# Later and denser preparation of the next head pair, a square root with a reciprocal, and edge copies on VectorE, in a two-block model kernel

## The edit

The front starts 26 steps into the round, not 22, and most of its inner `yield`s are taken out, so that what took 18 steps takes 11. The inverse root of the keys' norms becomes Sqrt on ScalarE and a reciprocal on VectorE, in place of Ln and Exp(-0.5 x) on ScalarE. Two copies of 12 columns (`kkt`'s edge and the decay `WC`) go from ScalarE to VectorE, and waits follow.

```diff
--- before.py
+++ after.py
@@ -2817,7 +2817,7 @@
 
     def later(self, front):
 
-        for _ in range(22):
+        for _ in range(26):
             yield
         yield from front
 
@@ -2863,7 +2863,6 @@
             turn(K, K.ps[6 + g], v, p0, n).then_inc(*fp.up(hp, "v", g))
             K.busy[6 + g] = [(fa, (hp, "v", g))]
         yield
-        yield
         for ri, (r0, rn) in enumerate(RNG):
             for d in range(2):
                 ds = slice(64 * d, 64 * d + 64)
@@ -2877,8 +2876,9 @@
                 vacant(K, 6 + ri)
                 P.h.matmul(K.ps[6 + ri][:, 0:rn], w2[ds, :], self.hw[ds, r0:r0 + rn], start=True, stop=True).then_inc(*fp.up(hp, d, "w", ri))
                 K.busy[6 + ri] = [(fa, (hp, d, "w", ri))]
-            for _ in range(6):
-                yield
+            yield
+            yield
+            yield
 
     def front_act(self, hp):
         K, fp, fa, fd, fg = self.K, self.fp, self.fa, self.fd, self.fg
@@ -2897,10 +2897,7 @@
             A.wait_ge(*fp.at(hp, "v", g))
             A.h.activation(self.vtok[hp % 2][:, p0 * 128:(p0 + n) * 128], K.ps[6 + g][:, 0:n * 128], ACT.Copy).then_inc(*fa.up(hp, "v", g))
         A.wait_ge(*fd.at(hp, "max", 1))
-        A.h.activation(en, en, ACT.Ln).then_inc(*fa.up(hp, "ln"))
-        A.wait_ge(*fa.at(hp, "ln"))
-        A.h.activation(en, en, ACT.Exp, scale=-0.5).then_inc(*fa.up(hp, "rs"))
-        yield
+        A.h.activation(en, en, ACT.Sqrt).then_inc(*fa.up(hp, "sqrt"))
         yield
         for ri, (r0, rn) in enumerate(RNG):
             for d in range(2):
@@ -2909,26 +2906,15 @@
                 A.h.activation(self.lane[d]["b"][:, r0:r0 + rn], K.ps[6 + d][:, 0:rn], ACT.Sigmoid, bias=PVC(K, "a0", d * 8 + hp)).then_inc(*fa.up(hp, d, "a", ri))
             yield
         for d in range(2):
-            e3, c = m3(ep), 63 * (1 - d)
             for ri, (r0, rn) in enumerate(RNG):
                 A.wait_ge(*fp.at(hp, d, "w", ri))
                 if d or hp:
-                    A.wait_ge(*(fd.at(hp, 0, "q0") if d else fd.at(hp - 1, 1, "q0")))
-                    A.wait_ge(*(fa.at(hp, 0, "wc") if d else fa.at(hp - 1, 1, "wc")))
+                    A.wait_ge(*(fd.at(hp, 0, "wc") if d else fd.at(hp - 1, 1, "wc")))
                 A.h.activation(ep[:, r0:r0 + rn], K.ps[6 + ri][:, 0:rn], ACT.Sigmoid, bias=PVC(K, "w0", d * 8 + hp)).then_inc(*fa.up(hp, d, "w", ri))
-            yield
             yield
             A.wait_ge(*fd.at(hp, d, "sum", 1))
             A.h.activation(ep, en, ACT.Exp, scale=-EXPH).then_inc(*fa.up(hp, d, "ep"))
             A.h.activation(en, en, ACT.Exp, scale=EXPH).then_inc(*fa.up(hp, d, "en"))
-            yield
-            A.wait_ge(*fd.at(hp, "kk"))
-            A.h.activation(m3(self.lane[d]["kkt"])[:, :, 63 - c:64 - c], m3(self.kk)[:, :, 63 - c:64 - c], ACT.Copy).then_inc(*fa.up(hp, d, "kkt"))
-            A.wait_ge(*fa.at(hp, d, "ep"))
-            if hp >= 2:
-                A.wait_ge(*self.out.at(hp - 2))
-            A.h.activation(self.WC[hp % 2][d], e3[:, :, c], ACT.Copy).then_inc(*fa.up(hp, d, "wc"))
-            yield
             yield
             yield
 
@@ -2946,9 +2932,10 @@
             V.h.tensor_scalar(en[:, r0:r0 + rn], K.ps[6 + ri][:, 0:rn], 1e-24, None, MAX).then_inc(*fd.up(hp, "max", ri))
         yield
         yield
-        V.wait_ge(*fa.at(hp, "rs"))
+        V.wait_ge(*fa.at(hp, "sqrt"))
+        V.h.reciprocal(en, en).then_inc(*fd.up(hp, "rec"))
+        V.wait_ge(*fd.at(hp, "rec"))
         V.h.tensor_tensor(self.kk, self.kk, en, MUL).then_inc(*fd.up(hp, "kk"))
-        yield
         yield
         yield
         for d in range(2):
@@ -2968,19 +2955,21 @@
             V.h.tensor_scalar(L["kd"], L["b"], -1.0, PVC(K, "k_a", hp), ADD, MUL).then_inc(*fd.up(hp, d, "kd0"))
             V.wait_ge(*fd.at(hp, d, "kd0"))
             V.h.scalar_tensor_tensor(out=L["kd"], in0=L["kd"], scalar=1.0, in1=k, op0=ADD, op1=MUL).then_inc(*fd.up(hp, d, "kd1"))
-            yield
             V.wait_ge(*fa.at(hp, d, "ep"))
             if hp:
                 V.wait_ge(*self.wg.at(hp - 1, d))
             V.h.tensor_tensor(L["rt"], r, ep[:, 0:512], MUL).then_inc(*fd.up(hp, d, "rt"))
-            yield
             k3, e3, q3 = m3(self.kk), m3(ep), m3(L["kkt"])
             V.wait_ge(*fd.at(hp, "kk"))
             if d == 0:
                 V.h.tensor_tensor(q3[:, :, 1:64], k3[:, :, 1:64], e3[:, :, 0:63], MUL).then_inc(*fd.up(hp, d, "q0"))
+                V.h.tensor_copy(q3[:, :, 0:1], k3[:, :, 0:1]).then_inc(*fd.up(hp, d, "kkt"))
+                wc = e3[:, :, 63]
             else:
                 V.h.tensor_tensor(q3[:, :, 0:63], k3[:, :, 0:63], e3[:, :, 1:64], MUL).then_inc(*fd.up(hp, d, "q0"))
-            yield
+                V.h.tensor_copy(q3[:, :, 63:64], k3[:, :, 63:64]).then_inc(*fd.up(hp, d, "kkt"))
+                wc = e3[:, :, 0]
+            V.h.tensor_copy(self.WC[hp % 2][d], wc).then_inc(*fd.up(hp, d, "wc"))
             V.wait_ge(*fd.at(hp, d, "kd1"))
             V.wait_ge(*fg.at(hp, d, "bon"))
             V.wait_ge(*fa.at(hp, d, "en"))
@@ -2990,7 +2979,7 @@
     def front_pool(self, hp):
         K, fa, fd, fg = self.K, self.fa, self.fd, self.fg
         G, bon = K.pool, self.bon[hp % 2]
-        for _ in range(6):
+        for _ in range(5):
             yield
         for d in range(2):
             L = self.lane[d]
@@ -3037,8 +3023,7 @@
                 K.busy[b + 2] = [(wa, (*key, name))]
                 turn(K, K.ps[b + 2], L[src], p0, n).then_inc(*wp.up(*key, name))
             claim(K, b, wa, *key, "L")
-            P.wait_ge(*fd.at(hp, d, "q0"))
-            P.wait_ge(*fa.at(hp, d, "kkt"))
+            P.wait_ge(*fd.at(hp, d, "kkt"))
             P.wait_ge(*fg.at(hp, d, "b"))
             many(K, n, BY_HE, by_rows(K, b, "chunks"), (heady(L["kkt"], p0), heady(L["b"], p0))).then_inc(*wp.up(*key, "L"))
             yield
@@ -3163,7 +3148,6 @@
             if hp:
                 V.wait_ge(*self.nd.at(hp - 1, "wkv", 1))
             V.wait_ge(*wp.at(*key, "ps"))
-            V.wait_ge(*self.fa.at(hp, d, "wc"))
             V.h.tensor_tensor(split(self.PH[d][:, cols], n), same(self.id64, n), both(K, b, n), SUB).then_inc(*wd.up(*key, "ph"))
             wide = wc[:, 2 * p0:2 * (p0 + n)].rearrange("p (i e) -> p e i", e=2).unsqueeze(3).broadcast_to([128, 2, n, 64])
             V.h.tensor_tensor(split(self.PS[d][:, cols], n), both(K, b, n, 64, 256), wide, MUL).then_inc(*wd.up(*key, "ps"))
```

## The program it belongs to

```python
def _rwkv_branches(u, mix, w_rkv, w0, w1, w2, a0, a1, a2, g1, g2, k_k, k_a, readout):
    ...
    kk = heads(k * k_k)
    kk = kk * lax.rsqrt(jnp.maximum(jnp.sum(kk * kk, axis=-1, keepdims=True), 1e-24))
    xw, xa = lerp(1), lerp(4)
    dirs = []
    for d in range(2):
        w_log = -jax.nn.softplus(-(w0[d] + jnp.tanh(xw @ w1[d]) @ w2[d]).astype(jnp.float32)) - 0.5
        decay = jnp.exp(-jnp.exp(w_log))
        a = jax.nn.sigmoid((a0[d] + (xa @ a1[d]) @ a2[d]).astype(jnp.float32))
        k_d = k * (1.0 + (a - 1.0) * k_a)
        dirs.append((heads(decay), heads(k_d), heads(a)))
    ...

def _wkv_scan(S0, decay, k, v, kk, a, r, reverse):
    ...
    def step(S, inp):
        w_t, k_t, v_t, kk_t, a_t = inp[:5]
        sa = jnp.einsum('bhvk,bhk->bhv', S, -kk_t)
        S = (S * w_t[:, :, None, :] + sa[..., None] * (kk_t * a_t)[:, :, None, :]
             + v_t[..., None] * k_t[:, :, None, :])
        y = jnp.einsum('bhvk,bhk->bhv', S, inp[5]) if len(inp) == 6 else None
        return S, y
    ...
```

## The kernel as it stood

| before | |
|---|---|
| median of 3 runs | 4187.73 us |
| the three runs | 4187.33, 4187.73, 4191.41 us |
| the profiled execution: time, span | 4191.41 us, 4190.1 us |
| granted TensorE clock, mean of the span | 0.93 |
| busy share PE, PEld, DVE, ACT, POOL | 90%, 57%, 38%, 29%, 30% |
| chain that ended last: PE, ACT, DVE, issue, POOL, DMA | 75%, 10%, 7%, 4%, 3%, 2% |

### Its profile

One profiled execution on the slowest core, in us unless ns is written; L12 is line 12 of the kernel. 1 busy time (PEld: TensorE's weight loads), 2 busy tenths in 40 slices (PEclk: granted clock), 3 DMA queues, 4 the chain that ended last, 5 costly groups with the idle time before them and its releaser, 6 DMA issues.

```text
span 4190.1 us, 72505 instructions
## 1 busy us (share of the span) xinstructions
PE 3762.8 (90%) x31936; PEld 2401.4 (57%) x31936; DVE 1572.5 (38%) x2834; ACT 1203.9 (29%) x2181; POOL 1265.7 (30%) x1118
## 2 busy tenths in 40 slices
PE   7997778989999989889899999797888888889998
PEld 3755565434444445555555555354666666748887
DVE  1344333134334122442433334402455555534444
ACT  3252222222111174342200001202555555511001
POOL 1310442002112113563433333101433433415444
PEclk9998777978899999999999999998899999989999
DMA  5420000520101212430111111221000000022222
GB/s 195 142 90 21 2 2 11 202 84 32 33 23 51 90 36 91 170 132 31 46 55 61 61 60 54 95 92 49 3 15 18 24 15 15 14 81 81 81 91 71
DMA packets 196130, 263.76 MB, mean 63 GB/s; under 512 B 6087, under 2 KB 149447, under 8 KB 193640
## 3 DMA queue, kind: packets, MB, share of 16 engines
q1 hardware_dynamic: 188880, 242.78, 17.6%
q10 hardware_dynamic: 6936, 16.35, 1.0%
HBM read 246.52 MB, written 12.58 MB: 62 GB/s over the span
## 4 chain that ended last, share of the span: by engine, by line
PE 75%; ACT 10%; DVE 7%; issue 4%; POOL 3%; DMA 2%; ACTq 0%; SPq 0%; DVEq 0%; POOLq 0%
PE ps L236 58%; PE ps L2759 3%; PE ps L759 2%; PE ps L484 1%; PE ps L774 1%; PE ps L786 1%; ACT mem L836 1%; PE ps L1936 1%; PE ps L378 1%; DVE mem L1159 1%; PE ps L493 1%; DVE mem L2684 1%; ACT mem L2694 1%; PE ps L1885 1%; DVE mem L650 1%
## 5 line engine op out<-in xcount | busy, mean ns | idle before, releaser
L236 PE MATMUL ps<-mem 64*64 64x64 f32 (+6 forms) x25440 | 2772.6, 305 | 173.8 <-ACT mem L661 36.0
L236 PEld LDWEIGHTS ps<-mem 64*64 64x64 f32 (+1 forms) x25440 | 1799.5, 157 | 1163.8 <-issue 701.1
L2662 POOL TENSOR_TENSOR mem<-mem 128x256 f32<-128x256 f32 (+1 forms) x264 | 240.7, 924 | 387.1 <-PE ps L236 231.3
L854 POOL TENSOR_SCALAR mem<-mem 128x768 f32<-128x768 f32 (+2 forms) x128 | 219.0, 1723 | 200.3 <-DVE mem L820 200.2
L2117 ACT ACTIVATE mem<-ps 128x384 f32<-128x384 f32 (+1 forms) x68 | 29.8, 438 | 642.9 <-PE ps L236 642.9
L2759 PE MATMUL ps<-mem 128*128 128x128 f32 x960 | 186.4, 315 | 22.9 <-DVE mem L2684 21.9
L591 POOL TENSOR_TENSOR mem<-mem 128x512 f32<-128x512 f32 (+1 forms) x72 | 74.7, 1055 | 430.1 <-ACT mem L586 428.8
L2104 POOL TENSOR_TENSOR mem<-mem 128x512 f32<-128x512 f32 (+1 forms) x68 | 85.0, 1250 | 391.0 <-PE ps L236 363.9
L2684 DVE TENSOR_TENSOR mem<-mem,ps 128x256 f32<-128x256 f32 (+1 forms) x220 | 109.3, 514 | 182.0 <-PE ps L236 181.1
L2692 ACT ACTIVATE mem<-ps 128x256 f32<-128x256 f32 (+1 forms) x220 | 101.4, 461 | 214.9 <-PE ps L2759 214.5
L2128 DVE TENSOR_TENSOR mem<-mem,ps 128x384 f32<-128x384 f32 (+1 forms) x68 | 33.2, 489 | 343.7 <-PE ps L236 343.7
(11 more groups left out here) (318 smaller groups left out, 4064.7 us busy)
## 6 DMA issues: line engine op xcount, KB each, us to landing
mem<-i_mod_w SPq DMA_DIRECT2D x48, 1024.0 KB, 6.9
mem<-i_ffn_wg SPq DMA_DIRECT2D x22, 1024.0 KB, 5.3
mem<-i_ffn_wu SPq DMA_DIRECT2D x22, 1024.0 KB, 5.3
mem<-i_e_w_in SPq DMA_DIRECT2D x16, 1024.0 KB, 5.8
mem<-i_o_w_in SPq DMA_DIRECT2D x16, 1024.0 KB, 5.7
mem<-i_ffn_wd SPq DMA_DIRECT2D x16, 1024.0 KB, 5.1
mem<-i_e_mod_w SPq DMA_DIRECT2D x12, 1024.0 KB, 6.0
mem<-i_o_mod_w SPq DMA_DIRECT2D x12, 1024.0 KB, 6.8
```

Source lines behind the costliest of these rows:

```text
L236: ins = e.h.matmul(out, l, r, start=(i == 0), stop=(i == n - 1))
L854: K.pool.h.tensor_scalar(w, w, stat(i, o, 1), None, MUL).then_inc(*nm.up(tag, i, o))
L2662: K.pool.h.tensor_tensor(m3(self.slot(l)), self.lraw, bm(C(K, f"cm{self.d}", l, 64), 2 * self.np), MUL).then_inc(*self.mk.up(key, l))
```

## Timing with the edit

| | before | after |
|---|---|---|
| median, 20 runs each | 4183.43 us | 4206.05 us |
| the profiled execution, span | 4190.1 us | 4206.6 us |
| granted TensorE clock, mean of the span | 0.93 | 0.929 |

A forecast was written before the change was run, and what follows sets the result against it. The prediction saw a chain between TensorE, ScalarE and VectorE, delayed by the next pair's in-order front. Its terms gave 15 to 19 us per front; at 17, seven fronts save 10.5 us: 4177 us, range 4140 to 4212.

The forecast's parts named there:

- The preparation of the next pair: Whole round: the front costs 18.5 us, 12.0 ahead of the inverse's levels; starting later leaves 2.5 us of those 12.0.
- Square root, sigmoids and their matmuls: First two levels of the inverse: Sqrt, the sigmoids with their load and their matmuls add 6 us of delay.
- Sqrt saves a load and a pass of ScalarE: ScalarE, per front: Sqrt replacing Ln and Exp saves a 1.28 us load and a 0.85 us pass, 2.1 us.
- the reciprocal takes most of that back: VectorE: the reciprocal costs between 0.85 and 6.8 us, partly hidden, so 2 us are counted per front.
- The small copies: Two small copies, moved to VectorE: they were expected to cost nothing that counts.
- The products in one piece and the second direction's exponentials: Last level: 3 us of Exp load and passes ahead of its copies, VectorE's products ahead of its subtraction; together 4 us.
- The sum: Cost of one front: 2.5 + 6 + 4 + 2 + 6.5 - 2.1, about 19 us at worst, 15 if reciprocal and products hide.
- The strongest way to the other side: Reciprocal takes its full 6.8 us and dense pieces stall every level: front 22 us, time 4212 us; slower given 0.31.

## Afterwards

### Why the prediction was wrong

The main cause of the 22.6 us: the change has VectorE issue all key products of one direction of the next pair in one go, between two of the subtractions that end the levels of a matrix inverse and that TensorE waits for. GpSimd multiplies at the same time and holds up VectorE's instructions, so the piece takes 8.7 us, and TensorE stands idle for up to 5.1 us until the subtraction behind it. Over six rounds TensorE's wait for these subtractions rises from 15.0 to 62.9 us, more than the 31.4 us that the change saves on its waits for the next pair's square and sigmoids. Three runs show it. With only this packing put into the kernel before, it took 4292.15 us against 4182.17 us (ratio 1.0274), though its pieces also wait for exponentials, which makes them longer there. With the packing undone for one of the two directions, the changed kernel took 4163.02 us against 4178.78 us, so that the rest of the change, with half the packing left, is a gain (0.9956). With one GpSimd product per direction left out, and VectorE's instructions as they were, the piece took 7.1 us and the kernel 4167.48 us (0.9967).

Point by point:

- The preparation of the next pair costs 18.5 us per round, 12.0 us of them ahead of the levels, where it holds back copies that the work waits for, and a later start saves 9.5 us there: about right in size. The lead-in fell from 22.1 to 11.5 us, 10.6 us less. But what TensorE waited for in it were the preparation's own square and sigmoids, 2.5 us and 3.1 us in that round, and no copy of the work.
- Square root, sigmoids and their matmuls hold up the first two levels by 6 us more: too high. With the reciprocal in them, for which 2 us more were given, they took 13.3 us against 12.2 us before, and the third level 7.2 us against 4.8 us.
- Sqrt saves a load and a pass of ScalarE, 2.1 us, and the reciprocal takes most of that back, as 2 us of it are not hidden: wrong on the second half. The reciprocal took 4.95 us, inside the range of 0.85 to 6.8 us that was given (its upper end took eight passes of ScalarE, a factor that no row shows), but the second subtraction followed it at once and TensorE hardly waited. With Ln and Exp put back the changed kernel took 4239.74 us, some 34 us more, so the swap is worth 4.9 us a round and not 0.1 us.
- The small copies cost nothing that counts: too low by the trace, open by the time. On VectorE the first takes 1.77 us, as it waits for GpSimd's product to end. With them back on ScalarE the time was 4196.09 us, about 10 us less than the changed kernel's; the two intervals (1.0023 to 1.0055 and 1.0043 to 1.0068) overlap, so the size is not settled.
- The products in one piece and the second direction's exponentials cost 4 us: this is the term that failed. It counted the last level alone, gave the products some 1 us beside 3 us for the exponentials, and had no word of GpSimd, although in the trace of the kernel before the last product already took 2.46 us where it met one of GpSimd's, and 0.95 us where it met none. The last two levels took 21.1 us against 9.5 us, 11.6 us more. The waits for the fourth and the fifth subtraction were 5.1 and 4.6 us at their longest, 10.5 us a round for all subtractions against 2.5 us before, and the granted clock fell to 0.68 in the stretch that holds them, so that the matmuls between the waits took longer as well.
- The sum: the levels as a whole grew by 15.1 us in that round, where the terms given for them came to 9.9 us, and the stretch behind them by 2.5 us, where none was given. The 6 us that were too high hid part of what the 4 us lacked; that the sum did not miss by more was luck. A round was forecast 1.5 us shorter and came out 5.1 us longer on the mean of six.
- The strongest way to the other side was named as the reciprocal in full and dense pieces that stall every level, at 4212 us. The half of it on the pieces came about, for the fourth and the fifth level; the reciprocal was not part of it. The 4206.05 us lie inside the range of 4140 to 4212 us, on the side opposite to the forecast of 4177 us.

What stays open: how long the 8.7 us piece would be, and how much of it would do harm, if GpSimd did nothing at all (only one of its two products was taken out), and what sets the clock in each stretch. Of the 30.8 us that the six rounds grew by, 22.0 us were idle time of TensorE and 8.7 us slower matmuls, at a mean granted clock of 0.92 against 0.96; what part of the slower clock the long waits brought was not tested.

### What to carry to other kernels

On an in-order engine that also serves the critical chain, side work counts by the longest piece between two chain instructions, not by its sum: with the products of one of two directions in four pieces the kernel took some 40 us less than with both in one. A piece that is moved whole only moves the wait: put behind the subtraction instead of ahead of it, it stopped the next instruction of the chain, 33.5 us for 27.0 us. And before a piece is sized from rows, look at what GpSimd runs beside it in the new place: here a product of 512 columns on VectorE took 2.30 us beside GpSimd's product, and 0.68 us with that one left out.

### What the runs showed of the hardware

- A reciprocal of 768 float32 columns on VectorE took 4.95 us, 6.45 ns a column, against 0.96 us for a product of the same width. The Trainium skill ("VectorE: DVE Perf Modes", section "First, the fixed hardware budget") has it as an iterated divide with a repeat count of 8. Read as eight times the time of that product, an estimate from the page's figure, it would be 7.7 us; the trace has 5.2 times that time, and the measurement decides.
- A VectorE copy of 12 float32 columns took 0.17 us while GpSimd had nothing to do and 1.77 us while GpSimd ran a product, ending with it.
- Where TensorE waited 5.1 us and then 4.2 us for VectorE, the granted clock of the stretch was 0.68, and four transposes took 1.12 us instead of 0.66 us. Earlier in the round they took 1.12 us too, behind waits of 0.3 us at most.
